# Nine single steps of a one-core hybrid encoder kernel, put elsewhere in their engines' order

## What was changed

Nothing that is computed changes. On ScalarE the copies of the first transposed S5 powers go ahead of the second round of input loads; the last gelu tanh goes one token copy later; the first half of the gated tanh of a head pair goes one token copy earlier; and the gate rank with a small store goes from the middle of head pair 0 to its end. On VectorE the last gelu product goes behind two other steps, the first gated product goes from the end of head pair 0 into the front of head pair 1, and the first query tile is taken out of PSUM ahead of a softmax step. On TensorE the third norm's sum comes one tile later, the last slot of the attention's output projection writes banks 4 to 7, and the second MLP's first slot waits for two units less. On the SyncE queue two weight loads wait longer: one for the outputs of the fourth head pair, the next for the landing of the first.

```diff
@@ -538,8 +538,10 @@
             sp.wait_ge(glu_done, 8)
             sp.wait_ge(cs_ready, NPAIR)
             sp.dma_start(X[:, 4], xT[:, 4]).then_inc(x_in[4], 16)
+            sp.wait_ge(ro_done, NPAIR)
             sp.dma_start(WR[:, 0], w[N_IN + 1]).then_inc(w_in[0], 16)
             sp.wait_ge(w_split, 2 * N_IN + 2)
+            sp.wait_ge(w_in[0], 16 * ((N_IN + 1) // 2 + 1))
             sp.dma_start(WR[:, 1], w[N_IN + 2]).then_inc(w_in[1], 16)
             with sp.Fori((N_IN + 3) // 2, SLOTS // 2) as i:
                 load(i)
@@ -685,7 +687,7 @@
                 wh = WH[:, s0 % 2].rearrange("p (k c) -> p k c", k=kt)
                 wl = WL[:, s0 % 2].rearrange("p (k c) -> p k c", k=kt)
                 if s0 > 0:
-                    pe.wait_ge(unit_evac, 2 * s0 - (2 if name in ("qkv", "up00") else 0))
+                    pe.wait_ge(unit_evac, 2 * s0 - (2 if name in ("qkv", "up00", "up10") else 0))
                 for n, k in enumerate(order):
                     wait(n)
                     if name == "in" and n == 1:
@@ -705,7 +707,7 @@
                                 last = mm(out, wl[:, k, wc], xh[:, k, cols], start=False, stop=(n == kt - 1))
                         if n == kt - 1:
                             last.then_inc(unit_done, 1)
-                    if L is not None and n == (2 if L > 1 else KT - 1):
+                    if L is not None and n == {0: KT - 1, 1: KT - 1, 2: 3, 3: 2}[L]:
                         norm(L)
 
             def slot(name, i, u, xh, xl, kt, first=None, between=None):
@@ -1480,9 +1482,8 @@
                 ao_part(0, (6, 7))
                 ao_part(1, (6, 7))
                 slot("ao", 1, 1, XHB, XLB, KT)
-                with pe.Fori(1, N_OUT // 2) as i:
-                    for u in range(2):
-                        slot("ao", 2 * i + u, u, XHB, XLB, KT)
+                slot("ao", 2, 0, XHB, XLB, KT)
+                slot("ao", 3, 1, XHB, XLB, KT, first=(4, 6))
 
             def up_slot(l, g, i, beside_norm=False):
 
@@ -1704,8 +1705,8 @@
                 u_out(0)
                 u_in(0)
                 u_out(1)
+                transposed_powers(0)
                 u_in(1)
-                transposed_powers(0)
                 u_out(2)
                 inputs_apart(0)
                 ends(0)
@@ -1849,11 +1850,11 @@
                 for i, t in enumerate(TOK_ORDER):
                     act.wait_ge(tr_done, 5 * p + i + 1)
                     fn(TOK[:, t, 0:4].rearrange("p a c -> p (a c)"), PS[:, TOK_BANK[i], :], ACT.Copy).then_inc(tok_ready, 1)
-                    if p == 0 and i == 3:
+                    if p == 0 and i == 4:
                         gelu_tanh(3)
                     if nxt and prev and i == 1:
                         next_keys(p + 1)
-                    if prev and i == 2:
+                    if prev and i == 1:
                         glu(p, 0)
                 if nxt and not prev:
                     next_keys(p + 1)
@@ -1886,10 +1887,6 @@
                     low_rank(p + 1, 1)
                 else:
                     ab_high(7)
-                if not prev:
-                    gate_rank()
-                    act.wait_ge(shift_ready, 17)
-                    act.dma_start(o_shift, ZL[:, :, :]).then_inc(stored, 16)
                 tile_au(p, 0, 2)
                 if nxt:
                     decays(p + 1)
@@ -1901,6 +1898,9 @@
                 tile_au(p, 1, 0)
                 tile_au(p, 2, 1)
                 if not prev:
+                    gate_rank()
+                    act.wait_ge(shift_ready, 17)
+                    act.dma_start(o_shift, ZL[:, :, :]).then_inc(stored, 16)
                     glu(0, 0)
                     glu(0, 1)
                 tile_o0(p)
@@ -2679,15 +2679,19 @@
                     gelu_arg(3)
                 steps(3, 4, 5)
                 tile_gm(p, 1)
+                if p == 1:
+                    for a in range(4):
+                        dve.wait_ge(y_relayout[a], 16 * 8)
+                    glu(0)
                 steps(6, 7)
                 tile_gm(p, 2)
                 tile_first(p, 0)
-                if p == 0:
-                    gelu_out(3)
                 if p > 0:
                     finish_1(p - 1)
                 tile_first(p, 1)
                 tile_first(p, 2)
+                if p == 0:
+                    gelu_out(3)
 
             def middle(p):
 
@@ -2744,10 +2748,6 @@
                     reads_in(p + 1)
                     bonus(p + 1)
                 sample_state(p)
-                if not prev:
-                    for a in range(4):
-                        dve.wait_ge(y_relayout[a], 16 * 8)
-                    glu(0)
 
             def rwkv():
                 for p in range(NPAIR):
@@ -2805,7 +2805,7 @@
                     dve.wait_ge(unit_done, u + 1)
                     xk = h2(X[:, k])
                     dve.wait_ge(x_in[k], 32 if k == 0 else 48)
-                    tt(xk, halves(2 * (k % 2)), xk, A).then_inc(unit_evac, 1)
+                    tt(xk, halves(2 * (k % 2) + (4 if k >= KT - 2 else 0)), xk, A).then_inc(unit_evac, 1)
                     norm_low(L, NORM_AT[L], k)
 
             def chain_sums(l, g, s):
@@ -3061,12 +3061,14 @@
                         sample_queries(p)
                     if n == 4 and p < 3:
                         query_evac(p, 1, 1)
+                    if q == 1:
+                        query_evac(0, 0, 0)
                     if q >= 1:
                         less_max(q - 1)
                     if n == 0 and p < 4:
                         query_inv(p)
                         spread_in(p)
-                    if 1 <= n <= 3 and p < 3:
+                    if 1 <= n <= 3 and p < 3 and q > 1:
                         query_evac(p, n // 3, 1 if n == 2 else 0)
                     if q >= 4:
                         out_low(q - 4)
```

## What the kernel has to compute

```python
z = rms_norm(x, g_norm) @ p['w_in']                      # layer 0
oa, shift_new, s_new = rwkv7_mix(z[..., :A_COLS], ...)   # low-rank decay, rate and gate, 64-token chunks in the kernel
ob, hr, hi = s5_mix(z[..., A_COLS:], h_re, h_im, p)      # S5:
    ...
    y = jax.nn.gelu(y)
    y = y * jax.nn.sigmoid(y @ p['w_glu'])               # "gated tanh and product" in the kernel
y = x + jnp.concatenate([oa, ob], axis=-1) @ p['w_out']
x = x + jnp.square(jax.nn.relu(rms_norm(x, g) @ w1)) @ w2    # MLP, both layers
q, k, v = rms_norm of the heads of rms_norm(x, g) @ p['w_qkv']   # layer 1
y = x + sink_softmax(q k^T / 8, band of two 64-frame chunks) v @ p['w_out']
```

## Where the time went without the edit

| what | value |
|---|---|
| median of three runs | 1523.2 us |
| the profiled execution's own time | 1525.69 us |
| its span | 1524.0 us |
| TensorE matmul (PE) busy | 1474.9 us, 97% |
| TensorE weight load (PEld) busy, beside PE | 1410.5 us, 93% |
| VectorE (DVE) busy | 1089.5 us, 71% |
| ScalarE (ACT) busy | 480.5 us, 32% |
| GpSimd (POOL) busy | 427.3 us, 28% |
| shares of the chain that ended last | PE 81%, DVE 10%, DMA 3%, issue 3%, ACT 2% |

### Its profile

The page is one execution under the profiler, slowest core; times in us unless marked ns, Lnnn a source line. Parts: engine busy times, 40 slices in busy tenths (PEclk is TensorE's granted clock), DMA queues, the critical chain, the costliest instruction groups (busy, mean ns, idle before and its releaser), DMA issues.

```text
span 1524.0 us, 34065 instructions
## 1 busy us (share of the span) xinstructions
PE 1474.9 (97%) x14104; PEld 1410.5 (93%) x14104; DVE 1089.5 (71%) x1804; ACT 480.5 (32%) x1005; POOL 427.3 (28%) x290
## 2 busy tenths in 40 slices
PE   6999989998999999999999999999999999999999
PEld 6999877786999999999999998878999999999999
DVE  6988966775557866967947965575579679479487
ACT  4011464445122403213214313664232132141231
POOL 0000000002333343333443343121333434324332
PEclk9999989999999999999999999999999999999999
DMA  8543440002333444343444554222443434444432
GB/s 320 184 140 116 136 117 18 11 17 74 120 118 134 144 159 155 135 153 132 149 161 152 191 163 148 91 91 89 166 151 138 145 142 145 166 151 151 162 128 108
DMA packets 54561, 204.65 MB, mean 134 GB/s; under 512 B 22304, under 2 KB 24368, under 8 KB 36048
## 3 DMA queue, kind: packets, MB, share of 16 engines
q1 hardware_dynamic: 25776, 102.37, 19.5%
q0 software_dynamic: 12608, 82.99, 16.1%
q10 hardware_dynamic: 16064, 17.63, 3.7%
HBM read 193.26 MB, written 11.55 MB: 134 GB/s over the span
## 4 chain that ended last, share of the span: by engine, by line
PE 81%; DVE 10%; DMA 3%; issue 3%; ACT 2%; ACTq 0%; DVEq 0%; SPq 0%; POOLq 0%
PE PS L1510 8%; PE PS L1508 8%; PE PS L1509 8%; PE PS L1523 7%; PE PS L1525 7%; PE PS L1524 7%; PE PS L732 3%; PE PS L733 3%; PE PS L734 3%; PE PS L814 2%; PE PS L807 1%; PE PS L1262 1%; PE PS L1264 1%; PE PS L1260 1%; DMA u_rows<-UF 1%
## 5 line engine op out<-in xcount | busy, mean ns | idle before, releaser
L1508 PE MATMUL PS<-XH,WH 128*128 128x320 f32 x960 | 297.0, 309 | 0.8 <-DVE HB L2855 0.8
L1509 PE MATMUL PS<-XL,WH 128*128 128x320 f32 x960 | 296.6, 309 | 0.0
L1510 PE MATMUL PS<-XH,WL 128*128 128x320 f32 x960 | 296.6, 309 | 0.0
L598 POOL TENSOR_TENSOR WL<-WR,WH 128x2048 fp32r<-128x2048 f32 x32 | 148.4, 4637 | 175.3 <-DMA WH<-in_w 175.3
L587 POOL TENSOR_TENSOR WL<-WR,WH 128x512 fp32r<-128x512 f32 x96 | 137.9, 1459 | 169.7 <-DMA WH<-in_w 72.4
L1508 PEld LDWEIGHTS PS<-XH,WH 128*128 128x128 f32 x960 | 180.2, 188 | 1.1 <-issue 1.0
L1509 PEld LDWEIGHTS PS<-XL,WH 128*128 128x128 f32 x960 | 180.2, 188 | 0.1
L1510 PEld LDWEIGHTS PS<-XH,WL 128*128 128x128 f32 x960 | 180.2, 188 | 0.0
L1523 PE MATMUL PS<-HB,WH 128*128 128x320 f32 x512 | 158.7, 310 | 3.6 <-DVE X L2902 1.7
L1524 PE MATMUL PS<-HB,WH 128*128 128x320 f32 x512 | 158.2, 309 | 0.0
L1525 PE MATMUL PS<-HB,WL 128*128 128x320 f32 x512 | 158.2, 309 | 0.0
(11 more groups left out here) (489 smaller groups left out, 3581.2 us busy)
## 6 DMA issues: line engine op xcount, KB each, us to landing
WR<-in_w SPq DMA_DIRECT2D x87, 1024.0 KB, 4.9
WH<-in_w POOLq DMA_DIRECT2D x54, 1024.0 KB, 5.7
WH<-in_w POOLq DMA_DIRECT2D x32, 768.0 KB, 4.7
X<-in_xT SPq DMA_DIRECT2D x16, 320.0 KB, 7.2
out<-X ACTq DMA_DIRECT2D x8, 320.0 KB, 2.2
x_spill<-X ACTq DMA_DIRECT2D x7, 320.0 KB, 2.7
X<-x_spill ACTq DMA_DIRECT2D x7, 320.0 KB, 5.5
u_rows<-UF ACTq DMA_DIRECT2D x4, 320.0 KB, 5.8
```

The source lines that it names most:

```text
L598: nc.gpsimd.tensor_tensor(WL[:, r], WR[:, r], WH[:, r].bitcast(F32), ALU.subtract).then_inc(w_split, 2)
L1508: mm(out, wh[:, k, wc], XH[:, k, cols], start=(k == 0), stop=False)
L1509: mm(out, wh[:, k, wc], XL[:, k, cols], start=False, stop=False)
L1510: last = mm(out, wl[:, k, wc], XH[:, k, cols], start=False, stop=(k == KT - 1))
```

## Forecast, written ahead of the run

The prediction took TensorE, busy 97% of the span, to bound the kernel almost everywhere. Its terms summed as 8.3 + 1.5 + 1.0 - 2.0 = 8.8 us gained, giving 1514.5 us, range 1510.5 to 1519.5.

## On the chip

Run time went down by 0.69%.

The changed kernel took 1511.27 us (median of 7 runs, 1509.17 to 1515.84) beside 1522.02 us of the kernel before (7 runs, 1517.99 to 1525.58): a ratio of 0.9931 with a 95% interval of 0.9913 to 0.9950, or 10.7 us less. The forecast was 1514.5 us, 1510.5 to 1519.5; the median lies 0.8 us inside its lower end.

What follows compares the result with a forecast made beforehand.

Steps and rivals of the forecast that it cites:

- The S5 copies: First S5 ends: TensorE's 2.6 us wait for the copied powers, held on ScalarE behind input loads, goes; 2.6 us gained.
- The last gelu tanh: Last Gram block, head pair 0: 2.8 us wait for a token copy, less 1.3 us for the tanh; 1.5 us gained.
- Gate rank and gated product: Head pair 0: both steps leave its busy spots; 1 us gained together.
- late weights: Output projection: delayed weight loads land late; with the gated product holding up head pair 1's state chain, some 10 us lost.
- Third norm, second query tile, second MLP's first slot: TensorE's waits for the last square, the first query tile leaving PSUM, and the MLP slot go: 1.6, 1.4 and 1.2 us.
- VectorE, nearly full in the S5 stage: S5 stage: perhaps 2 us of the gains come back as waits for VectorE.

## Review

### Why the prediction came true, and which terms were off

The main cause is that TensorE, which bounds the kernel, no longer stands still where another engine's list, or a weight load, held up what it needed. In the profiled executions its idle time fell from 49.1 to 38.2 us. These waits and the half clock behind some of them gave 10.7 us (ratio 0.9931, 0.9913 to 0.9950). The moves in the S5 and RWKV stages with the two weight loads, without the rest, gave 8.1 us (0.9947, 0.9928 to 0.9967); the three moves of the attention and norms alone gave 2.7 us (0.9982, 0.9968 to 0.9996). The product of the two ratios is 0.9929: the two parts add up to the whole. So the mechanism of the forecast held, and its 1514.5 us with it. But its sum of 8.8 us was put together from terms that erred both ways, and that the total came so close is in part luck:

- **The S5 copies: 2.6 us, the wait of TensorE for copies that ScalarE made behind a round of loads.** The mechanism held: with this step alone the wait was gone, and TensorE was 4.2 us ahead behind it, 2.6 us of wait and 1.6 us because the half clock that followed the pause was gone too. With the pause filled by 18 matmuls of no use, and no time saved in it, the granted clock stayed at full and the next 5 us went 1.5 us faster. But the size was that of one execution. The copies stand behind loads that need a store to have landed. In the profile of before the store took 8.9 us and the wait was 2.6; in another trace with the same order the wait was 1.5 with no half clock behind it, and in a third the copies were ready in time. Alone, the step gave 1.5 us of time (0.9990, 0.9973 to 1.0008), which the noise does not tell from nothing.
- **The last gelu tanh: 1.5 us, a wait of 2.8 us for a token copy behind it, less the 1.28 us of the tanh, which is soon needed.** The wait for the token copy fell from 2.8 to 0.7 us, and the wait of the values product for the gelu product rose from 0.4 to 1.9 us, which the forecast had foreseen in kind. It had read the row wrong: the 1.28 us were the loading of the tanh's table, and the tanh itself came behind it with 0.74 us, as the rows below show. By its own reasoning the term was 2.8 - 1.28 - 0.74 = 0.8 us. By the values product TensorE gained 0.6 us in the changed kernel, with a half clock there as before (0.66 from 191 to 196 us; before, 0.66 from 194 to 199). Without the three moves of the attention there was no half clock there (1.00 from 191 to 199 us), and it gained 1.8 us; with the S5 step alone, where the clock was not halved either but the tanh stood in its old place, it gained 0.8 us. So the traces put the move at some 0.6 to 1.0 us.

ScalarE in the kernel before (start us, us, what): the table, the tanh, and the token copy that TensorE waits for.

```profile
192.63 1.28 ACT L1688 ACT_TABLE_LOAD   x1
193.93 0.74 ACT L1688 ACTIVATE UF<-UF 128x640 f32<-128x640 f32 x1
194.57 0.58 ACT L1851 ACTIVATE TOK<-PS 128x512 f32<-128x512 f32 x1
```

- **Gate rank and gated product: 1.0 us together, a guess for two steps that leave busy spots; the term most in error.** With the gate rank alone put back early, in one run, TensorE lost 3.6 us in head pair 0: 0.5 us as a longer wait for the square roots of the next keys and 0.5 us idle with no releaser, the rest with a granted clock of 0.69 over 11 us where the changed kernel has 1.00. Over 205 to 226 us all five traces with the gate rank early have a granted clock of 0.84 to 0.92, and all three with it late 1.00. The gated product, now in the front of head pair 1, does hold up the state chain (a wait of 1.2 us against 0.7): in the changed kernel TensorE gained 0.7 us ahead of it and lost 1.3 us there. The forecast had feared 10 us from this and from late weights together. The earlier gated tanh, for which the forecast had no term, took the wait for it (2.0 us in three pairs) down to 0.5 us and brought 1.0 us in each of head pairs 2 and 3.
The one run with the loads early again took 1511.23 us, beside 1511.27 us of the changed kernel, so its time shows no loss. No weight came too late for the output projection: TensorE was busy in all of the changed kernel's 388 to 460 us.
- **Third norm, second query tile, second MLP's first slot: waits of 1.6 + 1.4 + 1.2 = 4.2 us.** In the trace of these three alone TensorE gained 2.6, 1.6 and 1.4 us where they act, but the time fell by 2.7 us (0.6 to 4.9, so 4.2 is not shut out). Behind the norm TensorE met weights that were not yet split (1.5 us) and a half clock, and lost 3.1 us before the place of the second query tile. The last of the three waits has no releaser in the profile; that TensorE waited there for two units to leave PSUM was inferred by the forecast. It was 1.2 us in the run without these moves and gone in both with them.
- **VectorE, nearly full in the S5 stage: a loss of 2.0 us.** It is busy in 112.1 of the 126 us from 60 to 186 us before, but the loss did not come there. With the S5 step alone TensorE kept its 4.2 us to the end of that stage, 107 us later, and waited for VectorE no more than before (0.3 us). A loss of this size came elsewhere: in the same trace TensorE lost 1.8 us between 387 and 836 us, nearly all of it the first MLP, where it waited 3.0 us for VectorE and for split weights and in the kernel before 2.0 us; the changed kernel's trace lost 2.6 us there. Other traces lost between nothing and 3.3 us there, so this differs from execution to execution.

What stays open: the traces put the gain at 14.4 us, of which 1.7 us arose at the start, where nothing was changed, and the times at 10.7 us. The profiled execution of before took 1525.69 us, 3.7 us over the median of its kernel in this comparison, which is the whole difference; its S5 wait of 2.6 us, the longest of three traces with that order, is a part of it. The half clock falls at different places from trace to trace in the RWKV and attention stages, and the runs don't tell how the times of all executions divide among the single moves. The moves of the last gelu tanh and of the gated tanh were not run alone, and the gate rank and the loads only in one run each.

### What to carry to other kernels

Where one engine bounds a kernel, list its waits by name, and look behind each of them for what else the held engine has in its list: a step that nobody needs soon (a round of loads, a gate, a store) is moved behind the one that is waited for. Price a wait with what comes behind it, the clock above all (here 1.5 us more behind a wait of 2.6 us), but take its size from more than one execution when a DMA's landing decides it (2.6 us, 1.5 us and none in three executions with the same order). Read which operation a row is before it is priced: a function on ScalarE had the loading of its table ahead of it here, 1.28 us beside 0.74. A load that is not needed yet was not free to issue here (two of them, issued early, went with 2.9 us of idle TensorE against 0.5 us): see what the stretch that it runs in has to fetch.

### What the runs showed of the hardware

A pause of TensorE cost more than itself in the profile of before. After 2.6 us of idling at 71.9 to 74.5 us the granted clock was at half for most of 75 to 79 us (0.57 on average); with matmuls in the pause's place it stayed at full, and the 5 us behind it went 1.5 us faster. In another execution a pause of 1.5 us at the same place brought no half clock. And the half clock also came with no long pause of TensorE shortly ahead of it: with the gate rank early it was 0.69 over 11 us in the first head pair of the RWKV stage, and the longest pause in the 17 us ahead of its fall was 0.5 us.

Instructions come by DMA: each of the eight traces has a queue of that kind (q8), with 89 packets of 16,384 bytes, 1.46 MB in all. The trace does not name the engine that they are for; that it is TensorE is inferred, since the n-th packet starts at nearly the same matmul from trace to trace (the 39th at the 4920th or 4921st in seven of eight). Two loads of 1 MB kept the next packets waiting: they started at 336.27, 347.98 and 353.32 us around loads issued at 343.24 and 348.62 us, 11.7 and 5.3 us apart, where they are 9.4 and 4.0 us apart with the loads put off, and TensorE stood still for 1.6 and 0.9 us. The profile of before, with the loads early too, agrees: 12.4 and 5.6 us apart, TensorE idle for 1.44 and 1.16 us.
